# Eight small ScalarE activations in place of VectorE's outer product for the samples' states, with dt's softplus moved into the filter loop

## The chip, the cores and the metric

The kernel runs on all 8 cores of one Trainium2 chip. Each core does one prompt sequence of 2048 tokens and 16 of the 128 sample tokens; the cores don't exchange anything. The metric is the device time of the slowest core in microseconds, as the median of several executions.

## The reference

One layer of a hybrid decoder. Cut to what matters here:

```
u = x * (1 + scale1) + shift1;  proj = u @ w_in  -> conv group [B|C|h] and SSM group [z|xBC|dt]
xBC -> causal conv (4 taps) + SiLU -> x, B, C
dt = softplus(dt_raw + dt_bias);  a = -exp(a_log)
prompt:  chunks of 128 tokens:  acs = cumsum(dt * a);  y = ((C B^T) * exp(segment sums)) (x dt)
         + C exp(acs) S;   S = S * exp(acs_end) + B^T (x dt exp(acs_end - acs))
sample:  S = S * exp(dt * a) + (x dt) outer B;   y = S . C      (one token, S is 1024 x 128)
y = (y + D x) * silu(z), normed; conv group: norm(B * conv3(C * h)); both @ w_out, LayerNorm, MLP
```

The outputs hold the sample states S too (16 per core, 0.52 MB each).

## The kernel before

The program is written by hand for each of the five engines: TensorE (PE), ScalarE (ACT), VectorE (DVE), GpSimd (POOL) and SyncE (SP), which only issues DMAs. Semaphores order them; an engine runs its list strictly in order, so whatever stands behind a waiting instruction waits too. `A(...)` is an activation (line 647), `tt`, `ts` and `stt` are VectorE's two-tensor, tensor-scalar and fused operations (lines 960, 964, 968), `mm` is a group of matmuls (line 42). Features lie on the partitions.

Stages: the adaLN product and u (to 76 us), the filter (to 180 us), the samples' stage (to 298 us), 16 chunks of the prompt's scan (to about 610 us), then the output product, LayerNorm, MLP and LayerNorm.

**The filter** (lines 315 to 341, 678 to 695, 1015 to 1036): 24 units, each one of 12 channel blocks by one half of the tokens (`UNITS`). PE multiplies w_in (16 matmuls of 128x512 into one of three PSUM buffers; in 12 of the units also the samples' 16 columns, `mm_xs`). ACT copies PSUM to `pre`, makes the first tap `ctmp` from it, and applies SiLU to the unit before (`silu_of`). DVE does the other three taps (`stt`, semaphore `tap`). In units 4 to 19 PE also makes dt's columns for one chunk, in unit 20 those of the samples. In unit 22 DVE adds dt's bias (`spA`) and finishes the samples' taps (5, 6, 7), for which ACT copies the last product to `nscs_sb`. The six activations of the two softplus (log(1 + exp(-|v|)), prompt `spB` and samples `t2s`) run behind the loop, and DVE's maxima and sums behind them. `dtS` is expanded from heads to channels by eight small fp32 matmuls (line 342).

**Before the samples** (lines 696 to 763, 1037 to 1061): `W1` (dt * a and its negative) and `W2` (log dt) are copied twice by POOL (lines 1430, 1433); PE makes the cumulative sums (`P_CUM`); ACT takes `acs`, `Ecol`, `dec` and `wst` from them; `dAch` is the samples' exp(dt * a). PE's `sum_rows` adds W1 and W2 into rows, which `split_rows` (ACT) and `rest_rows` (DVE) split into three bf16 parts `AA`. `z_chunk(i)` multiplies z for chunk i; `silu_z(i)` (ACT) writes it to one of two buffers `zst` and issues its store to `zscr`.

**The samples** (lines 1063 to 1083): for each of 16, ACT makes `rhsj` (`row_j`), PE spreads the sample's B and C over all partitions in PSUM bank 4 or 5 (`rows_j`), POOL decays the state (line 1437), and DVE does four operations on 128x1024: the outer product into `T1s`, its addition to the state, the product with C, and the sum. The states are in four buffers `Stb`: SP stores state j behind its addition and loads state j+3 once sample j-1 is read and its store has landed (lines 1558 to 1564). At j = 5 POOL issues the load of `SEL` and four loads of w_ada. In the order of the code ACT does `silu_z(i)`, then `row_j(i)`; PE `z_chunk(i)`, then `rows_j(i-1)`.

**Chunk 0** begins behind them: PE waits for the last sample's sum and two memsets, ACT, DVE and POOL each for the stores of all 16 states, since the scan's buffers (`xTb`, `xdtw`, `CBm`, `Lh`, `Mq`) lie over `Stb`.

```
dve.wait_ge(p_bcj, j + 1)
tt(T1v, Bv, xv, ALU.mult).then_inc(v_st, 1)          # 128x1024, the outer product
dve.wait_ge(l_sd, j + 1)                             # POOL's decay
tt(St2, St2, T1s, ALU.add).then_inc(v_st, 1)
tt(T1v, St..., Cv, ALU.mult).then_inc(v_st, 1)
dve.tensor_reduce(out=ysm[:, :, j], ...).then_inc(v_st, 1)
```

## Time and profile before

| | us |
|---|---|
| median of 3 runs | 1253.85 |
| profiled execution | 1256.99 |
| its span, slowest core (7) | 1255.4 |
| spans of the 8 cores | 1245.9 to 1255.4 |
| mean granted TensorE clock | 0.96 |
| PE, DVE, ACT, POOL busy | 1082.8, 770.2, 536.3, 328.4 |
| DMA moved | 110.90 MB, mean 88 GB/s |

All rows are of core 7, in microseconds from the start of its span. In a timeline a row has start, duration, engine, line, operation, output<-input, shapes and a count (several of a kind may be merged); in brackets the idle time ahead of it and who ended it. "In a group" means busy time in total and mean ns of one, then idle time and its releasers. A row of stretches has the stretch, its length, the busy time and count of PE, weight loads, DVE, ACT and POOL, then PE's granted clock (1.00 is 2.4 GHz, 0.50 is 1.2), the DMA engines' busy share and GB/s.

### The profile page before, as it was taken

What the parts mean: (1) busy time and instruction counts of PE and PEld (TensorE: products, weight loads), DVE (VectorE), ACT (ScalarE), POOL (GpSimd) and SP (SyncE); (2) the same over time, 40 slices, a digit from 0 to 9 for tenths busy, and PEclk for the clock granted to TensorE, in tenths of its full rate; (3) what the DMA queues carried; (4) which work ended last, traced back from release to release, by engine and by line L of the source; (5) the groups of instructions that cost most, each with busy time, mean ns of one, the idle gap of its engine ahead of it and who ended that gap; (6) DMA issues with size and microseconds to landing.
All of it is one profiled execution on the core that took longest, in us unless ns stands there. A gap on an engine that the chain in (4) does not pass through costs nothing.

```text
span 1255.4 us, 21190 instructions; the slowest of 8 cores (1245.9 to 1255.4 us)
## 1 busy us (share of the span) xinstructions
PE 1082.8 (86%) x7097; PEld 538.0 (43%) x7097; DVE 770.2 (61%) x1065; ACT 536.3 (43%) x846; POOL 328.4 (26%) x358
## 2 busy tenths in 40 slices
PE   0079979785999999899699999999999999999974
PEld 0034444232554554454344444444444444444443
DVE  1079976786788889888525557444444344444685
ACT  0077765321566566666316556301310230033565
POOL 1112123242556655554332230000000000001531
PEclk9999988996999999999899999999999999999996
DMA  9991044992356554331650040321222222221123
GB/s 227 229 187 30 1 77 155 250 298 98 61 118 110 102 117 77 69 78 35 191 199 1 1 79 6 68 34 35 43 42 35 35 34 47 38 35 20 43 92 135
DMA packets 32696, 110.90 MB, mean 88 GB/s; under 512 B 4112, under 2 KB 6800, under 8 KB 31104
## 3 DMA queue, kind: packets, MB, share of 16 engines
q0 software_dynamic: 17952, 48.18, 22.8%
q1 hardware_dynamic: 12336, 52.99, 13.1%
q10 hardware_dynamic: 2304, 8.39, 1.9%
q8 instruction: 60, 0.98, 0.3%
q14 instruction: 44, 0.36, 0.1%
HBM read 128.88 MB, written 28.83 MB: 126 GB/s over the span
## 4 chain that ended last, share of the span: by engine, by line
PE 54%; DVE 21%; issue 8%; DMA 8%; ACT 7%; DVEq 1%; POOL 0%; ACTq 0%; POOLq 0%; SPq 0%
PE PS L42 52%; DVE s_R L968 11%; DVE s_R L960 7%; ACT s_R L647 6%; DMA s_WR<-w_ada 5%; DMA nss<-s_R 1%; DMA s_U<-woutb 1%; DMA s_R<-sts 1%; DVE s_R L1083 1%; PE PS L538 1%; DVE s_U L965 1%; PE PS L454 1%; DVE s_U L960 1%; ACT s_small L647 0%; ACT s_U L647 0%
## 5 line engine op out<-in xcount | busy, mean ns | idle before, releaser
L42 PE MATMUL PS<-s_R,s_WR 128*128 128x512 bf16 (+2 forms) x3024 | 533.0, 335 | 3.5 <-DVE s_R L960 1.7
L42 PEld LDWEIGHTS PS<-s_R,s_WR 128*128 128x128 bf16 x3024 | 253.7, 98 | 278.8 <-issue 5.8
L42 PE MATMUL PS<-s_U,s_WR 128*128 128x512 bf16 (+1 forms) x1440 | 282.1, 342 | 19.2 <-ACT s_R L647 10.5
L647 ACT ACTIVATE s_U<-PS 128x512 f32<-128x512 f32 (+1 forms) x171 | 83.7, 509 | 307.4 <-PE PS L42 304.6
L968 DVE SCALAR_TENSOR_TENSOR s_R<-PS,s_mod,s_R 128x512 f32<-128x512 f32 (+1 forms) x168 | 121.1, 723 | 145.2 <-PE PS L42 145.1
L647 ACT ACTIVATE s_R<-PS 128x1024 f32<-128x1024 f32 (+4 forms) x207 | 151.7, 755 | 111.0 <-PE PS L42 52.0
L42 PEld LDWEIGHTS PS<-s_U,s_WR 128*128 128x128 bf16 x1440 | 118.9, 98 | 143.0 <-issue 29.9
L960 DVE TENSOR_TENSOR s_R<-PS,s_U 128x512 bf16<-128x512 f32 (+1 forms) x160 | 91.4, 586 | 126.6 <-ACT s_U L647 126.5
L968 DVE SCALAR_TENSOR_TENSOR s_R<-s_R,s_vecs 128x1024 f32<-128x1024 f32 (+1 forms) x96 | 127.7, 1330 | 38.2 <-ACT s_R L647 33.8
L960 DVE TENSOR_TENSOR s_R<-PS,s_R 128x512 f32<-128x512 f32 (+1 forms) x162 | 122.1, 792 | 24.9 <-PE PS L42 17.6
L1470 POOL TENSOR_TENSOR s_R<-s_R 128x512 bf16<-128x512 f32 x64 | 102.4, 1600 | 130.2 <-DVE s_R L1183 68.8
L42 PE MATMUL PS<-s_R,s_U 128*128 128x512 bf16 (+1 forms) x496 | 108.0, 373 | 2.5 <-ACT s_R L647 2.5
L647 ACT ACTIVATE s_R<-s_R 128x512 f32<-128x512 f32 (+5 forms) x91 | 76.3, 842 | 54.6 <-DVE s_R L960 53.5
L647 ACT ACTIVATE s_R<-s_R,s_vecs 128x1024 bf16<-128x1024 f32 (+1 forms) x64 | 73.4, 1148 | 32.1 <-DVE s_R L968 19.7
L1521 POOL TENSOR_TENSOR s_U<-s_U,s_R 128x512 f32<-128x512 f32 (+1 forms) x53 | 61.4, 1159 | 94.0 <-DVE s_R L968 93.2
L960 DVE TENSOR_TENSOR s_R<-s_R 128x1024 f32<-128x1024 f32 (+5 forms) x56 | 66.4, 1207 | 14.9 <-POOL s_R L1437 7.2
L647 ACT ACTIVATE s_U<-s_R 128x512 bf16<-128x512 f32 (+1 forms) x72 | 41.1, 579 | 79.3 <-DVE s_R L968 54.6
L42 PEld LDWEIGHTS PS<-s_R,s_U 128*128 128x128 bf16 x496 | 45.7, 101 | 66.9 <-issue 21.3
L298 POOL DMA_DIRECT2D s_WR<-w_down x16 | 8.5, 529 | 219.0 <-PE PS L42 204.8
L42 PE MATMUL PS<-s_cTb,s_WR 128*128 128x17 bf16 x384 | 12.3, 172 | 60.3 <-DMA s_WR<-w_ada 60.3
L647 ACT ACTIVATE s_R<-s_U,s_vecs 128x512 f32<-128x512 f32 (+1 forms) x72 | 54.2, 760 | 13.9 <-DVE s_U L960 13.0
L968 DVE SCALAR_TENSOR_TENSOR s_R<-s_R,s_small,s_vecs 128x512 bf16<-128x512 f32 x32 | 55.2, 1764 | 2.2 <-ACT s_small L647 2.2
(161 smaller groups left out, 853.8 us busy)
## 6 DMA issues: line engine op xcount, KB each, us to landing
s_R<-x SPq DMA_DIRECT2D x8, 2048.0 KB, 20.5
s_WR<-w_in POOLq DMA_DIRECT2D x36, 256.0 KB, 9.0
s_R<-sts SPq DMA_DIRECT2D x16, 512.0 KB, 7.8
zscr<-s_R ACTq DMA_DIRECT2D x16, 512.0 KB, 6.3
nss<-s_R SPq DMA_DIRECT2D x16, 512.0 KB, 4.6
s_WR<-w_ada POOLq DMA_DIRECT2D x32, 256.0 KB, 6.0
s_R<-zscr SPq DMA_DIRECT2D x16, 512.0 KB, 4.3
s_WR<-w_up POOLq DMA_DIRECT2D x16, 512.0 KB, 5.2
```

Of the source, the lines that this page charges most:

```text
L42: last = pe.matmul(out, lhsT=l, rhs=m, start=(i == 0), stop=(i == len(pairs) - 1))
L298: pool.dma_start(out=slot(slot_m(b)).rearrange("p k c -> p (k c)"), in_=(w_up_d if kind == "u" else w_down_d)[q * 4 + n]).then_inc(d_w[slo ...
L454: last = pe.transpose(out=pbb[0][:, kx * 128:(kx + 1) * 128], in_=ymix[:, 8 + kx, ch], identity=identb[:])
L538: pe.matmul(pb[6][:, 0:n], lhsT=ones, rhs=lsum[:, 0:n], start=True, stop=True).then_inc(L["p_mean"], 1)
L647: A = lambda out, in_, func=AF.Copy, **kw: act.activation(out=out, in_=in_, func=func, **kw)
L960: return dve.tensor_tensor(out=out, in0=in0, in1=in1, op=op)
L965: return dve.tensor_scalar(out=out, in0=in0, scalar1=s1, scalar2=s2, op0=op0, op1=op1)
L968: return dve.scalar_tensor_tensor(out=out, in0=in0, scalar=s, in1=in1, op0=op0, op1=op1)
L1083: dve.tensor_reduce(out=ysm[:, :, j], in_=T1s.rearrange("p (k n) -> p k n", n=128), axis=AX.X, op=ALU.add).then_inc(v_st, 1)
L1470: pool.tensor_tensor(out=Mq[q], in0=Lh[q % 2].rearrange("p (h t) -> p h t", t=128), in1=bc(CBm[c % 2][:, q // 2, :].unsqueeze(1), [128, 4, ...
L1521: pool.tensor_tensor(out=lsum[:, 0:n], in0=X1(0, t0, n) if kk == 1 else lsum[:, 0:n], in1=X1(kk, t0, n), op=ALU.add).then_inc(L["l_sum"], 1)
```

## The change

The sample's outer product goes to ACT (`outer(j)`, eight activations of 128x128 with a per-partition scale) for samples 4 to 15, into two buffers `OutB`; samples 0 to 3 stay on DVE (`NOLD`). DVE's state addition reads it, and POOL's decay of a state waits for the addition of the sample before. dt's products move to units 4 to 12, the expansion to unit 18, the softplus on ACT to unit 21 and on DVE to unit 22. Behind the filter the order on ACT, PE and DVE changes. The scan's buffers change places, so that each engine waits in chunk 0 for one of the four store semaphores only, at its first use; part of chunk 0's work is put ahead of the last sample's end, and `load_conv(1)` is issued in chunk 0. Only changed lines are shown, with their indentation cut.

Semaphore numbers, buffers:

```diff
-P_DT, P_DTS, P_DTX, P_BCT, P_CUM, P_ROWS, P_ZS, P_SN, P_QS = 1, 2, 3, 4, 6, 7, 9, 10, 11
+P_DTS, P_DT, P_DTX, P_BCT, P_CUM, P_ROWS, P_ZS, P_SN, P_QS = 1, 2, 3, 4, 6, 7, 9, 10, 11
...
-a_aa, v_aa, a_z, l_w = (sem(n) for n in ("a_aa", "v_aa", "a_z", "l_w"))
+a_aa, v_aa, a_z, l_w, a_ou = (sem(n) for n in ("a_aa", "v_aa", "a_z", "l_w", "a_ou"))
...
-Mq = [r2b(i * 256, 512).rearrange("p (h s) -> p h s", s=128) for i in range(4)]
+xTb = [r2b(i * 512, 1024) for i in range(2)]
...
-xTb = [r2b(2048 + i * 512, 1024) for i in range(2)]
-xdtw = r2b(3072, 1024)
-CBm = [r2f(3584 + i * 256, 256).rearrange("p (g s) -> p g s", s=128) for i in range(2)]
+xdtw = r2b(2048, 1024)
+CBm = [r2f(2560 + i * 256, 256).rearrange("p (g s) -> p g s", s=128) for i in range(2)]
+Mq = [r2b(3072 + i * 256, 512).rearrange("p (h s) -> p h s", s=128) for i in range(4)]
...
+OutB = [r2f(10752 + i * 1024, 1024) for i in range(2)]
+NOLD = 4
+st_add = lambda j: 4 * j + 2 if j < NOLD else 4 * NOLD + 3 * (j - NOLD) + 1
+st_mul = lambda j: st_add(j) + 1
+st_all = lambda j: st_add(j) + 2
```

PE:

```diff
-    if 4 <= u < 20:
-      c = u - 4
-      if c == 0:
-        pe.wait_ge(d_wdt, 16)
-        pe.wait_ge(modv, 1)
-      last = mm(pe, pb[6][:, c * 16:(c + 1) * 16], [(Uv[:, kk, c * 128:(c + 1) * 128], wdt[:, kk, :]) for kk in range(8)])
-      if c == 15:
+    if u == 4:
+      pe.wait_ge(d_wdt, 16)
+      pe.wait_ge(modv, 1)
+      mm(pe, pb[6][0:16, 256:272], [(wdt[:, kk, :], Uv[:, kk, T:NTOK]) for kk in range(8)]).then_inc(p_prep, 1)
+    if 5 <= u < 13:
+      for c in (2 * (u - 5), 2 * (u - 5) + 1):
+        last = mm(pe, pb[6][:, c * 16:(c + 1) * 16], [(Uv[:, kk, c * 128:(c + 1) * 128], wdt[:, kk, :]) for kk in range(8)])
+      if u == 12:
...
-    if u == 20:
-      mm(pe, pb[6][0:16, 256:272], [(wdt[:, kk, :], Uv[:, kk, T:NTOK]) for kk in range(8)]).then_inc(p_prep, 1)
-  pe.wait_ge(a_prep, A_DTS)
-  pe.wait_ge(sp_dve, 1)
-  pe.wait_ge(d_selh, 16)
-  for k in range(8):
-    last = pe.matmul(pb[6][:, 256 + k * 16:256 + (k + 1) * 16], lhsT=selh[0:16, k * 128:(k + 1) * 128], rhs=dtS, start=True, stop=True)
-  last.then_inc(p_prep, 1)
+    if u == 18:
+      pe.wait_ge(a_prep, A_DTS)
+      pe.wait_ge(sp_dve, 1)
+      pe.wait_ge(d_selh, 16)
+      for k in range(8):
+        last = pe.matmul(pb[6][:, 256 + k * 16:256 + (k + 1) * 16], lhsT=selh[0:16, k * 128:(k + 1) * 128], rhs=dtS, start=True, stop=True)
+      last.then_inc(p_prep, 1)
...
-      pe.wait_ge(v_st, 4 * (j - 2) + 3)
+      pe.wait_ge(v_st, st_mul(j - 2))
...
-  pe.wait_ge(tap, 72)
...
-    last = pe.transpose(out=pb[5][0:16, k * 128:(k + 1) * 128], in_=xcs[:, 8 + k, :], identity=ident)
+    last = pe.transpose(out=pb[7][0:16, k * 128:(k + 1) * 128], in_=xcs[:, 8 + k, :], identity=ident)
...
+  z_chunk(2)
+  pe.wait_ge(tap, 72)
+  rows_j(0)
+  rows_j(1)
...
-  pe.wait_ge(ac_dve, 1)
+  pe.wait_ge(ac_dve, 2)
...
-  rows_j(0)
-  rows_j(1)
-  z_chunk(2)
...
-  pe.wait_ge(v_st, 4 * NS)
...
-  pe.wait_ge(g_dve, 2)
...
+    else:
+      pe.wait_ge(v_st, st_mul(NS - 1))
...
+    else:
+      pe.wait_ge(g_dve, 1)
...
+    if c == 0:
+      pe.wait_ge(g_act, 1)
```

ACT:

```diff
-    if u == 22:
-      act.wait_ge(p_prep, P_DTS)
+    if u == 14:
+      act.wait_ge(p_prep, P_DT)
...
+    if u == 21:
+      A(spB, spA, AF.Abs).then_inc(sp_act, 1)
+      act.wait_ge(sm_dve, 1)
+      A(t2s, t1s, AF.Abs).then_inc(sm_act, 1)
+      act.wait_ge(sp_act, 1)
+      A(spB, spB, AF.Exp, scale=-1.0).then_inc(sp_act, 1)
+      act.wait_ge(sm_act, 1)
+      A(t2s, t2s, AF.Exp, scale=-1.0).then_inc(sm_act, 1)
+      act.wait_ge(sp_act, 2)
+      A(spB, spB, AF.Ln, bias=1.0).then_inc(sp_act, 1)
+      act.wait_ge(sm_act, 2)
+      A(t2s, t2s, AF.Ln, bias=1.0).then_inc(sm_act, 1)
...
+    if u == 23:
+      act.wait_ge(mm_xs, 12)
+      A(nscs_sb[:, :, :, 2], pb[7][:, 0:192].rearrange("p (k j) -> p k j", j=NS)).then_inc(a_prep, 1)
...
-  act.wait_ge(mm_xs, 12)
-  A(nscs_sb[:, :, :, 2], pb[7][:, 0:192].rearrange("p (k j) -> p k j", j=NS)).then_inc(a_prep, 1)
-  silu_of(23)
...
-  act.wait_ge(sp_dve, 1)
-  A(spB, spA, AF.Abs).then_inc(sp_act, 1)
-  act.wait_ge(sp_act, 1)
-  A(spB, spB, AF.Exp, scale=-1.0).then_inc(sp_act, 1)
-  act.wait_ge(sp_act, 2)
-  A(spB, spB, AF.Ln, bias=1.0).then_inc(sp_act, 1)
-  act.wait_ge(sm_dve, 1)
-  A(t2s, t1s, AF.Abs).then_inc(sm_act, 1)
-  act.wait_ge(sm_act, 1)
-  A(t2s, t2s, AF.Exp, scale=-1.0).then_inc(sm_act, 1)
-  act.wait_ge(sm_act, 2)
-  A(t2s, t2s, AF.Ln, bias=1.0).then_inc(sm_act, 1)
-  act.wait_ge(ac_dve, 4)
-  A(W2[:, :, 0, 16:32], ldt.rearrange("p (c h) -> p c h", h=16), AF.Ln).then_inc(ac_act, 1)
-  act.wait_ge(sm_dve, 4)
-  A(dAch, dAch, AF.Exp).then_inc(sm_act, 1)
-  act.wait_ge(p_prep, P_BCT)
-  A(BCtok[0:16, :], pb[5][0:16, :]).then_inc(sm_act, 1)
...
-    act.wait_ge(sm_act, 5)
+    act.wait_ge(sm_act, 4)
...
+    else:
+      act.wait_ge(silu, 23 + i)
...
+  def outer(j):
+    act.wait_ge(p_bcj, j + 1)
+    if j >= NOLD + 2:
+      act.wait_ge(v_st, st_add(j - 2))
+    else:
+      act.wait_ge(p_prep, P_ROWS + 1)
+    for k in range(8):
+      last = A(OutB[j % 2][:, k * 128:(k + 1) * 128], pb[4 + j % 2][:, (k // 4) * 128:(k // 4 + 1) * 128], scale=xdts[:, k, j:j + 1])
+    last.then_inc(a_ou, 1)
+  silu_z(0)
+  act.wait_ge(p_prep, P_BCT)
+  A(BCtok[0:16, :], pb[7][0:16, :]).then_inc(sm_act, 1)
...
+  silu_of(23)
+  silu_z(1)
+  act.wait_ge(sm_dve, 4)
+  A(dAch, dAch, AF.Exp).then_inc(sm_act, 1)
+  act.wait_ge(ac_dve, 4)
+  A(W2[:, :, 0, 16:32], ldt.rearrange("p (c h) -> p c h", h=16), AF.Ln).then_inc(ac_act, 1)
...
-  silu_z(0)
-  silu_z(1)
...
+  outer(4)
...
+    if i >= 6:
+      outer(i - 1)
+  outer(15)
...
-    if c == 0:
-      act.wait_ge(g_dve, 5)
-      A(sqs.rearrange("p k j -> p (k j)"), gs[:].rearrange("p k j -> p (k j)"), AF.Square).then_inc(g_act, 1)
...
-        for i in range(4):
-          act.wait_ge(d_nss[i], 64)
+        act.wait_ge(d_nss[0], 64)
...
+      if c == 0:
+        act.wait_ge(v_st, st_add(NS - 1))
...
+      if c == 0:
+        act.wait_ge(d_nss[1], 64)
...
+      if c == 0:
+        act.wait_ge(g_dve, 5)
+        A(sqs.rearrange("p k j -> p (k j)"), gs[:].rearrange("p k j -> p (k j)"), AF.Square).then_inc(g_act, 1)
```

DVE:

```diff
-    if u == 22:
+    if u == 14:
...
+    if u == 19:
+      dve.wait_ge(p_prep, P_DTX)
+      tt(t13, pb[6][:, 256:384].rearrange("p (k j) -> p k j", j=NS), bc(vecs[:, V_DTBCH:V_DTBCH + 8].unsqueeze(2), [128, 8, NS]), ALU.add).then_inc(sm_dve, 1)
...
-  dve.wait_ge(p_prep, P_DTX)
-  tt(t13, pb[6][:, 256:384].rearrange("p (k j) -> p k j", j=NS), bc(vecs[:, V_DTBCH:V_DTBCH + 8].unsqueeze(2), [128, 8, NS]), ALU.add).then_inc(sm_dve, 1)
-  dve.wait_ge(sp_act, 3)
-  ts(spA, spA, 0.0, op0=ALU.max).then_inc(sp_dve, 1)
-  dve.wait_ge(sp_dve, 2)
-  tt(dtall, spA, spB, ALU.add).then_inc(sp_dve, 1)
-  dve.wait_ge(sp_dve, 3)
+      dve.wait_ge(sp_act, 3)
+      ts(spA, spA, 0.0, op0=ALU.max).then_inc(sp_dve, 1)
+      dve.wait_ge(sm_act, 3)
+      ts(t1s, t1s, 0.0, op0=ALU.max).then_inc(sm_dve, 1)
+      dve.wait_ge(sp_dve, 2)
+      tt(dtall, spA, spB, ALU.add).then_inc(sp_dve, 1)
+      dve.wait_ge(sm_dve, 2)
+      tt(k2(dtch), t1s, t2s, ALU.add).then_inc(sm_dve, 1)
+      dve.wait_ge(sp_dve, 3)
+      ts(ldt, dtall, 2.0 ** -60, op0=ALU.max).then_inc(ac_dve, 1)
+      dve.wait_ge(sm_dve, 3)
+      tt(dAch, dtch, bc(anegch[:, :].unsqueeze(2), [128, 8, NS]), ALU.mult).then_inc(sm_dve, 1)
+  dve.wait_ge(a_prep, A_XCS)
+  tt(xdts, xcs[:, 0:8, :], dtch, ALU.mult).then_inc(sm_dve, 1)
...
+  dve.wait_ge(silu, 24)
...
-  ts(ldt, dtall, 2.0 ** -60, op0=ALU.max).then_inc(ac_dve, 1)
...
-  dve.wait_ge(ac_dve, 1)
+  dve.wait_ge(ac_dve, 2)
...
-  dve.wait_ge(sm_act, 3)
-  ts(t1s, t1s, 0.0, op0=ALU.max).then_inc(sm_dve, 1)
-  dve.wait_ge(sm_dve, 2)
-  tt(k2(dtch), t1s, t2s, ALU.add).then_inc(sm_dve, 1)
-  dve.wait_ge(sm_dve, 3)
-  tt(dAch, dtch, bc(anegch[:, :].unsqueeze(2), [128, 8, NS]), ALU.mult).then_inc(sm_dve, 1)
-  dve.wait_ge(a_prep, A_XCS)
-  tt(xdts, xcs[:, 0:8, :], dtch, ALU.mult).then_inc(sm_dve, 1)
-  dve.wait_ge(ac_act, 4)
-  tt(wst, acs, pb[6][:, 256:512], ALU.subtract).then_inc(ac_dve, 1)
...
-    if j == 0:
-      dve.wait_ge(sm_dve, 5)
-    dve.wait_ge(p_bcj, j + 1)
+    St2 = St.rearrange("p k n -> p (k n)")
...
-      dve.wait_ge(v_st, 4 * j)
-    tt(T1v, Bv, xv, ALU.mult).then_inc(v_st, 1)
-    dve.wait_ge(v_st, 4 * j + 1)
+      dve.wait_ge(v_st, st_all(j - 1))
+    if j < NOLD:
+      if j == 0:
+        dve.wait_ge(sm_dve, 5)
+      dve.wait_ge(p_bcj, j + 1)
+      tt(T1v, Bv, xv, ALU.mult).then_inc(v_st, 1)
+      dve.wait_ge(v_st, 4 * j + 1)
+    else:
+      dve.wait_ge(a_ou, j - NOLD + 1)
...
-    St2 = St.rearrange("p k n -> p (k n)")
-    tt(St2, St2, T1s, ALU.add).then_inc(v_st, 1)
-    dve.wait_ge(v_st, 4 * j + 2)
+    tt(St2, St2, T1s if j < NOLD else OutB[j % 2], ALU.add).then_inc(v_st, 1)
+    dve.wait_ge(v_st, st_add(j))
...
-    dve.wait_ge(v_st, 4 * j + 3)
+    dve.wait_ge(v_st, st_mul(j))
...
+  dve.wait_ge(ac_act, 4)
+  tt(wst, acs, pb[6][:, 256:512], ALU.subtract).then_inc(ac_dve, 1)
...
+  dve.wait_ge(v_aa, 4)
+  dve.memset(Sbf, 0.0).then_inc(g_dve, 1)
...
-  dve.wait_ge(v_st, 4 * NS)
+  dve.wait_ge(v_st, st_all(NS - 1))
...
-  dve.memset(Sbf, 0.0).then_inc(g_dve, 1)
...
-  dve.wait_ge(v_st, 4 * NS)
...
-        for i in range(4):
-          dve.wait_ge(d_nss[i], 64)
+        dve.wait_ge(d_nss[2], 64)
```

POOL:

```diff
-  load_conv(1)
...
-  pool.wait_ge(sm_act, 4)
+  pool.wait_ge(sm_act, 5)
...
+    if j > NOLD:
+      pool.wait_ge(v_st, st_add(j - 1))
...
-  pool.wait_ge(v_st, 4 * NS)
-  pool.wait_ge(g_dve, 2)
+  pool.wait_ge(v_st, st_add(NS - 1))
...
-        for i in range(4):
-          pool.wait_ge(d_nss[i], 64)
+        pool.wait_ge(d_nss[3], 64)
...
+    if c == 0:
+      pool.wait_ge(g_dve, 2)
+      load_conv(1)
```

SP:

```diff
-    sp.wait_ge(v_st, 4 * j + 2)
+    sp.wait_ge(v_st, st_add(j))
...
-      sp.wait_ge(v_st, 4 * (j - 1) + 3)
+      sp.wait_ge(v_st, st_mul(j - 1))
```

## Rows read from the trace of the kernel before

**Rows 1.** The page: the chain that ended last, share of the span by engine
```profile
PE 54%; DVE 21%; issue 8%; DMA 8%; ACT 7%; DVEq 1%; POOL 0%; ACTq 0%; POOLq 0%; SPq 0%
```

**Rows 2.** The chain in order of time, samples: start us, us, what
```profile
227.35 13.06 DMA nss<-s_R
240.48 12.24 DMA s_R<-sts
```

**Rows 3.** Who waited for whom, 172 to 325 us: total, times, longest
```profile
POOL s_R L1437 <- DMA s_R<-sts: 62.9, 12, 17.5
```

**Rows 4.** Busy time by stretch; last three: granted clock, DMA share, GB/s
```profile
223.30:245.90 22.60, 18.66 (x73) 7.10 (x72) 17.79 (x15) 6.98 (x8) 4.64 (x6) 1.00 1.01 230
245.90:284.70 38.80, 28.37 (x156) 11.45 (x156) 32.26 (x25) 10.75 (x13) 15.70 (x8) 0.89 0.96 301
```

**Rows 5.** Timeline of DVE: AA's rows behind sample 0, sample 4's outer product
```profile
203.77 2.35 DVE L960 TENSOR_TENSOR s_R<-PS,s_R 96x1024 f32<-96x1024 f32 x2 [5.93 <-ACT s_R L647]
...
224.66 1.23 DVE L960 TENSOR_TENSOR s_R<-PS,s_R 128x1024 f32<-128x1024 f32 x1
```

**Rows 6.** Groups by shape, ACT, 178 to 300 us
```profile
L647 ACT ACTIVATE s_R<-PS 128x128 f32<-128x128 f32 x1 | 0.3, 277 | 1.2 <-PE PS L42 1.2
```

**Rows 7.** Timeline of ACT in the filter: start us, us, operation, idle before
```profile
161.55 1.01 ACT L647 ACTIVATE s_R<-PS 128x1024 f32<-128x1024 f32 x1
162.76 1.15 ACT L647 ACTIVATE s_R<-s_R,s_vecs 128x1024 f32<-128x1024 f32 x1 [0.20 <-ACT s_R L647]
...
165.52 1.01 ACT L647 ACTIVATE s_R<-PS 128x1024 f32<-128x1024 f32 x1
```

**Rows 8.** Timeline of ACT behind the filter: softplus, first two rows
```profile
181.21 1.28 ACT L647 ACT_TABLE_LOAD   x1
182.50 1.92 ACT L647 ACTIVATE s_R<-s_R 128x256 f32<-128x256 f32 x5
...
188.05 1.33 ACT L647 ACTIVATE s_R<-s_R,s_cst 16x512 f32<-16x512 f32 x2
```

**Rows 9.** Timeline of ACT in the samples: one z SiLU and row
```profile
223.55 1.02 ACT L647 ACTIVATE s_R<-PS 128x1024 f32<-128x1024 f32 x1 [1.05 <-PE PS L42]
...
225.13 0.72 ACT L647 ACTIVATE s_R<-s_R,s_cst 16x512 f32<-16x512 f32 x1 [0.56 <-ACT s_R L647]
```

**Rows 10.** Timeline of POOL: first four decays and the last one
```profile
188.14 8.50 POOL L1437 TENSOR_TENSOR s_R<-s_R 128x1024 f32<-128x1024 f32 x4
...
286.48 1.91 POOL L1437 TENSOR_TENSOR s_R<-s_R 128x1024 f32<-128x1024 f32 x1 [4.71 <-DMA s_R<-sts]
```

**Rows 11.** Timeline of DVE: end of sample 15 and start of chunk 0
```profile
296.83 1.22 DVE L1083 TENSOR_REDUCE s_R<-s_R 128x8 f32<-128x1024 f32 x1
298.40 0.91 DVE L1110 MEMSET s_R<- 128x1024 f32 x1 [0.35 <-DVE s_R L1083]
...
303.33 1.23 DVE L960 TENSOR_TENSOR s_R<-s_R 128x1024 bf16<-128x1024 bf16 x1 [1.87 <-ACT s_R L647]
...
308.68 1.29 DVE L960 TENSOR_TENSOR s_R<-PS,s_R 128x512 f32<-128x512 f32 x2 [1.44 <-PE PS L42]
```

**Rows 12.** Groups by shape, DVE, 178 to 300 us: the samples' add
```profile
L960 DVE TENSOR_TENSOR s_R<-s_R 128x1024 f32<-128x1024 f32 x16 | 23.5, 1469 | 9.8 <-POOL s_R L1437 7.2 <-DVE s_R L960 2.6
```

**Rows 13.** Timeline of DVE, filter and the softplus behind it
```profile
160.32 2.66 DVE L968 SCALAR_TENSOR_TENSOR s_R<-s_R,s_vecs 128x1024 f32<-128x1024 f32 x2
...
183.53 0.29 DVE L964 TENSOR_SCALAR s_R<-s_R 128x256 f32<-128x256 f32 x1 [4.01 <-ACT s_R L647]
```

**Rows 14.** Timeline of PE: dt product, unit, head expansion, z product at low clock
```profile
99.25 0.34 PE L42 MATMUL PS<-s_wdt,s_U 128*128 128x16 bf16 x8
...
160.55 3.61 PE L42 MATMUL PS<-s_U,s_WR 128*128 128x512 bf16 x16 [0.17 <-DVE s_R L968]
...
172.89 3.11 PE L342 MATMUL PS<-s_small,s_R 16*128 16x16 f32 x16 [4.57 <-DVE s_R L960]
...
193.69 4.51 PE L42 MATMUL PS<-s_R,s_U 128*128 128x512 bf16 x12 [2.54 <-ACT s_R L647]
```

4 lines of the change are left out of this document (2 added, 2 removed).

## The prediction

> **What bounds the kernel now.** I read the chain first. Over the whole span it is mostly TensorE (PE) with a share of VectorE (DVE) [rows 1]; the change touches only the stretch from 80 to 325 us, so I followed the chain there. It runs through DVE in the filter, then through the sixteen samples. Inside these it goes once through transfers: a state's store takes 13.06 us and the next load 12.24 us before the chain is back on DVE [rows 2]. The table of waits says the same: GpSimd (POOL), which decays each state, waits 62.9 us in twelve places for loads [rows 3]. So the samples have two limits close together, DVE's four operations and the DMA engines. By the stretches, the DMA share is 1.01 from 223.3 to 245.9 us (the late weights and SEL are loaded there too, and only 230 GB/s move), and 0.96 at 301 GB/s up to 284.7 us [rows 4]. The reader is to see that an average DMA share near a quarter hides a stage in which it is full.
>
> **Sixteen samples on DVE.** The operation that leaves DVE takes 1.23 us [rows 5] and 0.10 to the next: 1.32 us for each of 12 samples, 15.9 us in all. DVE's sample falls from 5.3 to 3.97 us. In its place ScalarE (ACT) gets eight activations a sample. None like them is in the trace. A 128x128 read of PSUM took 277 ns [rows 6]; a pointer for the scale adds 0.14 us (1.15 against 1.01 for 128x1024) [rows 7]; two neighbours overlap by 0.11 us (two of 0.72 in 1.33) [rows 8, 9]. So 0.31 us each, 2.5 for eight; bounds are 0.17 (no surcharge) and 0.72 (as the 16x512 one), 1.4 and 5.8 us for eight. ACT's round of z SiLU, its store's issue and the row's copy is 1.58 us to the copy's start [rows 9] and 0.61 more. ACT's new round is 4.7 us, 4.75 with its waits. Behind the outer product stands the next z SiLU; PE's next-but-one z product waits for that, but PE's own round (a z product at 3.6 and a row at 1.05) is shorter. So by engines alone the round would be 4.75 us, set by ACT.
>
> The transfers don't shrink. Each round moves a state in, a state out and a z tile out, 0.52 MB each, 1.57 MB. At 301 GB/s and a share of 0.96, a full DMA moves 313, so a round needs 5.0 us. Done from the other side: from 223.3 us to the last load's landing the DMA engines were full but for 4% of the last 38.8 us, 1.6 us [rows 4]; before that samples 1 to 3 run, which keep four operations and AA's waits, so their unused part stays. I take back 1.6 us, and 0.8 for a share slightly above 1. The last load landed at 286.4, where POOL's last decay begins [rows 10]; with these and the 1.0 us of the next part it lands at 283. Behind it now stand the decay (2.0) and DVE's add, product and sum (3 x 1.32), so the samples end at 289.1 instead of 298.05 (296.83 + 1.22) [rows 11]. **Gain 9 us**: 3.4 by the load and 5.6 because DVE no longer lags behind it. Decays wait for the add of the sample before; the add costs 1.47 us on average [rows 12] against 1.22 for the sum of as many elements [rows 11], as it met decays. That is 0.25 x 11 = 2.7 us off DVE, which here has room anyway: counted as nothing, 2.7 if DVE led.
>
> **Filter and prelude.** The 4.01 us for which DVE stood before the softplus' maximum [rows 13] go. In their place ACT does both softplus halves between the copy and the first tap of unit 21. In a unit of 3.97 us (ACT's copies at 161.55 and 165.52) the tap starts 2.44 after DVE's start at 160.32 and ends at 3.59 [rows 7, 13], so ACT has 0.4 us to spare. It gets two Abs (0.5), a table load (1.28) and four activations (about 1.2), by the five that took 1.92 and the load [rows 8]: 2.9, so the tap is ready 2.3 us late. Then SiLU needs its table back, 1.28 us more, and unit 22 is 2.9 us late in all. DVE's moved small operations cost the same inside as outside; a 1.4 us wait for the samples' last tap goes. PE's dt product is doubled in units 5 to 12: 0.34 each [rows 14], 0.31 behind others; three in a row with a sample product delay PE by 0.9, later 1.5 at most, and a unit is finished 1.3 to 1.5 us before ACT reads it (PE 160.55 plus 3.61 [rows 14], ACT's copy at 165.52). Hidden, 0.5 us if not. The head expansion took 3.11 us [rows 14] after an idle PE; at full clock in unit 18 half of that, hidden too, 1.5 us if not.
>
> Behind the filter (now ending near 182.3, 3 us later) ACT holds the last SiLU, a z SiLU, a second pair of table loads and dA's exponential before W2's logarithm. POOL's decays stand behind the copies of W2, so the first begins at 188.3, as before (188.14) [rows 10]. wst's subtraction moves behind sample 0, and the PE sums of the rows wait for it to about 196.4. PE stands idle for some 10 us before, so they start at the lower clock: a z product that began like that took 5.37 us where one takes 3.6 [rows 14], and the sums get 1.6 us longer. DVE's rows, which waited 5.93 us to 203.77 [rows 5], come at 202.8. Gain 1.0 us, already in the load above; bounds -3 (both hidden PE terms and ACT's order exposed) and +4 (the whole old wait).
>
> The Trainium skill, "ScalarE: Activation LUTs", section "What ACT_TABLE_LOAD costs", gives 1.28 us for a load and a drain of 1.38 for each switch. By that the two added in the filter would cost some 2.8 us more; the row of the load has nothing of it, as it begins 0.08 us after the Abs and is followed at once.
>
> **Start of chunk 0.** Before, everything waited for the last sample, both memsets and all four stores. From the end of the sums to the first conv product was 10.6 us (298.05 to 308.68) with two waits for ACT and PE [rows 11]. Now PE's transposes, one conv product, the first segment and CB stand ahead of sample 15's end. They use the 6 to 9 us in which PE was idle. Left on DVE: a memset to 1.3 us, three small ones to 2.4, xdtw 1.23 and CBm 0.42: 3.8 us with overlaps. That is 6.8 us less; the later wait for po gives a few tenths. **Gain 7 us**, bounds 2 (if the store of sample 15, which Mq now waits for, lands late) and 8.5. POOL issues three loads (1.7 us) between its first weighting and the decay; the second weighting still ends about when PE wants it, at most 1.7 us lost. load_conv(1) is needed two chunks later. The square of the samples is behind the first exponential and waits for DVE's three small ones, which end before DVE's xdtw: free.
>
> **Sum.** 9 + 7 = 16 us off the profiled execution's 1256.99 (span 1255.4), 1241.0. That execution is 3.1 us over the median of the runs; the same 16 us off the median give 1237.9, forecast 1238. Behind chunk 0 PE is busy throughout and nothing has room, so the gain is passed on in full.
>
> **Rivals.**
> *A, forecast:* DMA full, round of 5.0 us: 1238, chance 0.50.
> *B, transfers give way:* with more outstanding they move as in the best single stretches and ACT's 4.75 us round leads from sample 4's add at 223.7 (1.0 earlier than the old outer product at 224.66 [rows 5], which is gone from DVE): 0.5 + 11 x 4.75 gives the last add at 276.5 and the end at 280.5. 17.5 + 7 = 24.5 us: 1229. For it: the share isn't at 1 all the time. Against: 12 to 13 us for a transfer when several are out [rows 2]. Chance 0.18. The Trainium skill, "DMA: Bandwidth & Descriptors", section "Where 436 GB/s comes from", puts the limit per core at about 358 GB/s; by it a round needs 4.4 us and this rival would hold, whereas the 38.8 us row has 301.
> *C, the store-to-load turn decides:* a buffer's load waits for its store, and 13.06 + 12.24 us [rows 2] recur, so the old pace from sample 4's add (1.40 behind 224.66, 72 us to the end) stays but for the last sample's 1.3 us. Gain 3.7 + 7 = 10.7: 1243. Against: it happened only beside the late weights. Chance 0.20.
> *D, slower:* the eight small activations cost what the 16x512 one does, 0.72 each. ACT's round is 8.0 us, the last add at 312, the end at 316: 18 us later, 7 given back, 1265. It begins to be a loss at a round of 7.0, 0.6 us each. For it: short operations pay mostly their fixed part. Against: 277 ns for the very shape [rows 6]. Chance 0.05.
> *E, table switches stall the filter:* if ACT's pipe must empty ahead of each of the two in the filter, by a long activation of 1.15 each [rows 7], 2.3 us go: 1240. Against: the 0.08 us. The drain that the Trainium skill gives ("What ACT_TABLE_LOAD costs") would be of this kind. Chance 0.07.
>
> **Numbers.** Range 1227 to 1247: B's low end to C's and the prelude's -3. Only D and tails are left out. 2% of 1253.85 is 25 us, about what a measurement of this kernel can tell from no change; the line is at 1228.8. Faster by more: most of B lies just above it, so 0.13. Slower by more: 0.02. Within: 0.85.
>
> **What would show it.** Right: a step of 2 to 3 us in DVE's filter at units 21 and 22, four table loads up to sample 15; rounds of about 5.0 us between adds from sample 5 with DVE waiting for ACT or POOL and a DMA share near 1; the last sum ending near 289; 4 us from it to the first conv product. Wrong: rounds of 4.7 (B), or 5.4 and more with ACT idle (C); outer products of over 3 us (D); the last part wrong if POOL or ACT wait for a store, or PE's idle time merely moves to behind CB.

## The result, and the profile after

The changed kernel takes 1242.24 us (median of 4 runs, 1242.0 to 1243.22) against 1253.85; the ratio is 0.991, interval 0.9891 to 0.9929: 11.6 us less, within 2%. Forecast was 1238, range 1227 to 1247. The profiled execution took 1243.22 us, span 1241.7, against 1256.99 and 1255.4: 13.8 us less. The kernel before, run again beside the experiments in four more jobs, had medians of 1255.5 to 1256.1, so 1253.85 lies low among its own repeats. Where one execution's slowest core would mislead, I took the mean over the eight cores of the moment at which the same instruction starts or ends. Executions in which a die was in the chip's slower state, at a lower granted clock, are left out of the times, and of three profiles in which some cores were (x2, x6, x11) only the others are read for what follows the samples.

Moments in us from the span's start, means over 8 cores. "Rows": DVE's first operation on AA's rows. "Samples": end of sample 15's sum. "Conv": first conv product on DVE. "Chunk 1": its CBm copy.

| kernel | filter ends | rows | last decay | samples | conv | chunk 1 | span |
|---|---|---|---|---|---|---|---|
| before | 178.5 | 203.3 | 285.4 | 296.9 | 306.8 | 325.3 | 1251.1 |
| after | 180.6 | 201.8 | 282.2 | 288.1 | 291.8 | 312.0 | 1237.9 |
| difference (before rounding) | +2.1 | -1.4 | -3.2 | -8.8 | -14.9 | -13.4 | -13.2 |

The gain is made by sample 15's sum (8.8) and on the way to the first conv product (6.2 more); 1.6 are given back between the first conv product and chunk 1 (20.1 us instead of 18.5). From there to the end nothing changes. The profiled execution of the kernel before was a long one: over all executions the mean span falls from 1249.5 (34 of them, in the four other jobs) to 1237.6 (four), 12.0 us. The page's chain after, by engine:

```profile
PE 55%; DVE 18%; DMA 10%; issue 9%; ACT 7%; POOL 1%; DVEq 0%; ACTq 0%; SPq 0%; POOLq 0%
```

Against [rows 1] DVE has 3 points less and DMA 2 more: the lag of DVE behind the last load is shorter, and the loads stay. Who waited for whom, after, 172 to 325 us (total, times, longest):

```profile
POOL s_R L1470 <- DMA s_R<-sts: 49.6, 8, 18.2
...
DVE s_R L988 <- POOL s_R L1470: 18.5, 7, 5.5
...
ACT s_R L656 <- DMA zscr<-s_R: 9.2, 3, 4.4
```

POOL still waits for loads ([rows 3] had 62.9 in twelve places), and DVE waits for POOL in turn: 18.5 us of idle time on the engine from which 12 operations were taken. The two stretches of [rows 4], after (start:end, length, busy time of PE, PEld, DVE, ACT, POOL, granted clock, DMA share, GB/s):

```profile
223.30:245.90 22.60, 19.75 (x70) 7.49 (x72) 15.59 (x13) 13.12 (x34) 8.43 (x8) 0.92 1.01 258
245.90:284.70 38.80, 33.48 (x170) 13.82 (x174) 24.72 (x21) 26.77 (x78) 13.78 (x8) 0.84 1.01 302
```

The DMA engines are now full from end to end: on this core the second stretch moved 301 GB/s at a share of 0.96 and moves 302 at 1.01. DVE is busy 24.7 us instead of 32.3 and ACT 26.8 instead of 10.8. Timeline of DVE after (start us, us, operation, idle before): filter, prelude, two adds, the end of the samples and chunk 0.

```profile
165.63 2.67 DVE L996 SCALAR_TENSOR_TENSOR s_R<-s_R,s_vecs 128x1024 f32<-128x1024 f32 x2 [2.14 <-ACT s_R L656]
...
170.30 2.67 DVE L996 SCALAR_TENSOR_TENSOR s_R<-s_R,s_vecs 128x1024 f32<-128x1024 f32 x2 [0.61 <-ACT s_R L656]
...
189.07 2.85 DVE L988 TENSOR_TENSOR s_R<-s_R 128x1024 f32<-128x1024 f32 x1 [4.10 <-POOL s_R L1470]
...
202.76 2.35 DVE L988 TENSOR_TENSOR s_R<-PS,s_R 96x1024 f32<-96x1024 f32 x2 [6.82 <-ACT s_R L656]
...
248.75 1.22 DVE L988 TENSOR_TENSOR s_R<-s_R 128x1024 f32<-128x1024 f32 x1 [5.54 <-POOL s_R L1470]
...
256.69 1.23 DVE L988 TENSOR_TENSOR s_R<-s_R 128x1024 f32<-128x1024 f32 x1 [4.06 <-POOL s_R L1470]
...
288.96 1.22 DVE L1114 TENSOR_REDUCE s_R<-s_R 128x8 f32<-128x1024 f32 x1
290.53 0.91 DVE L1145 MEMSET s_R<- 128x1024 f32 x1 [0.35 <-DVE s_R L1114]
...
292.40 1.23 DVE L988 TENSOR_TENSOR s_R<-s_R 128x1024 bf16<-128x1024 bf16 x1
293.54 0.42 DVE L1215 COPY s_R<-PS 128x256 f32<-128x256 f32 x1
293.88 1.28 DVE L988 TENSOR_TENSOR s_R<-PS,s_R 128x512 f32<-128x512 f32 x2
...
299.97 5.14 DVE L996 SCALAR_TENSOR_TENSOR s_R<-s_R,s_vecs 128x1024 f32<-128x1024 f32 x2 [1.68 <-ACT s_R L656]
```

The softplus costs the filter 2.14 + 0.61 us. Sample 0's add waits 4.10 us for the first decays, and the rows still wait, 6.82. Adds wait for POOL, which waits for loads. From the last sum (end 290.18) to the first conv product there are 3.7 us with no wait for another engine. Core 7 before took 10.6 ([rows 11]; the mean is 9.9) with three, of which [rows 11] leaves out the one for CBm:

```profile
306.82 0.42 DVE L1183 COPY s_R<-PS 128x256 f32<-128x256 f32 x1 [2.26 <-PE PS L473]
```

And then, a few lines on, two conv taps take 5.14 us. The row merges two that are quite unequal; taken one by one they are:

```profile
299.97 3.75 DVE L996 SCALAR_TENSOR_TENSOR s_R<-s_R,s_vecs 128x1024 f32<-128x1024 f32 x1 [1.68 <-ACT s_R L656]
```

```profile
303.82 1.28 DVE L996 SCALAR_TENSOR_TENSOR s_R<-s_R,s_vecs 128x1024 f32<-128x1024 f32 x1
```

Before, the same two took 3.63 us in all, the first 1.42.

POOL's timeline after over the same end (same columns):

```profile
284.29 1.91 POOL L1470 TENSOR_TENSOR s_R<-s_R 128x1024 f32<-128x1024 f32 x1 [3.43 <-DMA s_R<-sts]
...
294.17 1.27 POOL L1501 TENSOR_TENSOR s_R<-s_R 128x512 bf16<-128x512 f32 x1 [6.41 <-DVE s_R L1215]
295.38 1.66 POOL L1419 DMA_DIRECT2D s_WR<-w_in  x3
297.03 1.94 POOL L1511 TENSOR_TENSOR s_R<-s_R 128x1024 f32<-128x1024 f32 x1
298.89 3.73 POOL L1501 TENSOR_TENSOR s_R<-s_R 128x512 bf16<-128x512 f32 x3
```

The last decay begins when its load lands, at 284.29 on this core (282.2 in the mean), and the samples end 5.9 us later: decay, add, product, sum, and nothing else. The three issues of 1.66 us push three weightings together at 298.89. The first tap starts among them and ends 1.1 us after the last.

PE stands behind the taps. Its timeline after, and its row of stretches for the 3 us that follow:

```profile
305.99 0.38 PE L42 MATMUL PS<-s_R 128*128 128x512 bf16 x1 [3.54 <-DVE s_R L988]
306.21 3.25 PE L42 MATMUL PS<-s_U,s_WR 128*128 128x512 bf16 x8
```

```profile
306.60:309.60 3.00, 3.00 (x14) 1.26 (x13) 0.64 (x1) 1.06 (x1) 0.00 (x0) 0.50 1.01 114
```

PE stood idle for 3.54 us and then runs at a granted clock of 0.50, 1.2 GHz: the eight matmuls take 3.25 us, which at 2.4 GHz take 1.89 (x3 below). All eight cores have such a low stretch between the first conv product and chunk 1, where before two had one: 19.7 us on these two, 18.1 on the other six. So two things gave back the 1.6 us, the tap and the clock; the experiments take them apart.

ACT's timeline after (same columns): table load, first outer product, and a z SiLU that waits for a store.

```profile
162.00 1.28 ACT L656 ACT_TABLE_LOAD   x1
163.30 1.12 ACT L656 ACTIVATE s_R<-s_R 128x256 f32<-128x256 f32 x4
...
219.16 2.17 ACT L656 ACTIVATE s_R<-PS,s_R 128x128 f32<-128x128 f32 x8
...
243.54 1.02 ACT L656 ACTIVATE s_R<-PS 128x1024 f32<-128x1024 f32 x1 [4.38 <-DMA zscr<-s_R]
```

### The profile page after: what moved, and what is told of

It reads as the page before. It is cut to its first block, busy times and chain, and to the rows that moved or that the text cites. A ratio compares the mean times of both kernels' runs of the same rounds, so it can differ in the third digit from the quotient of the medians.

```text
span 1241.7 us, 21182 instructions; the slowest of 8 cores (1231.7 to 1241.7 us)
## 1 busy us (share of the span) xinstructions
PE 1075.6 (87%) x6984; PEld 538.5 (43%) x7097; DVE 753.8 (61%) x1053; ACT 561.7 (45%) x944; POOL 329.3 (27%) x358
## 4 chain that ended last, share of the span: by engine, by line
PE 55%; DVE 18%; DMA 10%; issue 9%; ACT 7%; POOL 1%; DVEq 0%; ACTq 0%; SPq 0%; POOLq 0%
PE PS L42 53%; DVE s_R L996 11%; ACT s_R L656 6%; DVE s_R L988 5%; DMA s_WR<-w_ada 5%; DMA nss<-s_R 3%; DMA s_R<-sts 1%; DMA s_U<-woutb 1%; PE PS L547 1%; DVE s_U L993 1%; DVE s_U L988 1%; PE PS L457 1%; POOL s_R L1470 0%; ACT s_small L656 0%; ACT s_U L656 0%
## 5 line engine op out<-in xcount | busy, mean ns | idle before, releaser
L42 PE MATMUL PS<-s_U,s_WR 128*128 128x512 bf16 (+1 forms) x1413 | 276.6, 342 | 24.6 <-ACT s_R L656 10.7
L988 DVE TENSOR_TENSOR s_R<-PS,s_R 128x512 f32<-128x512 f32 (+1 forms) x150 | 107.4, 758 | 22.3 <-PE PS L42 15.3
L988 DVE TENSOR_TENSOR s_R<-s_R 128x1024 f32<-128x1024 f32 (+5 forms) x56 | 63.7, 1160 | 27.7 <-POOL s_R L1470 18.5
L42 PE MATMUL PS<-s_cTb,s_WR 128*128 128x17 bf16 x384 | 12.3, 173 | 58.7 <-DMA s_WR<-w_ada 58.7
## 6 DMA issues: line engine op xcount, KB each, us to landing
s_WR<-w_in POOLq DMA_DIRECT2D x36, 256.0 KB, 10.6
```

The lines of the kernel that those rows point to most:

```text
L42: last = pe.matmul(out, lhsT=l, rhs=m, start=(i == 0), stop=(i == len(pairs) - 1))
L988: return dve.tensor_tensor(out=out, in0=in0, in1=in1, op=op)
```

## The experiments

The theory: the DMA engines set the samples' pace, ACT's outer product has room, the softplus in the filter is nearly neutral, the rest comes from chunk 0's start. Each kernel is the changed one with the edit shown. Times are medians, ratios are against the kernel before in the same job; "samples", "rows" and the like are the table's means, against those of after.

**x1: the outer product of all 16 samples on DVE again** (with it goes the decay's wait for the add before).

```diff
-        NOLD = 4
+        NOLD = 16
...
-            outer(4)
...
-                if i >= 6:
-                    outer(i - 1)
-            outer(15)
```

> The changed kernel with the outer products of all 16 samples on VectorE again (and no ordering of the decays, which goes with it). Theory A (the transfers are full in the samples' stage, ScalarE's outer products help only where VectorE lags behind the last loads): the last load lands within 2 us of where it does in the changed kernel (284.3 on its slowest core), and the last sum ends 5 to 6 us later than there, near 296; time 1247 to 1249. Rival B' (the product's place sets every sample's round): 12 x 1.3 = 16 us later, time near 1258.

1250.23 us, ratio 0.9954 (0.9937 to 0.9971). Timelines of POOL and of DVE in x1:

```profile
286.25 1.91 POOL L1466 TENSOR_TENSOR s_R<-s_R 128x1024 f32<-128x1024 f32 x1 [5.05 <-DMA s_R<-sts]
```

```profile
292.06 1.22 DVE L984 TENSOR_TENSOR s_R<-PS,s_R 128x1024 f32<-128x1024 f32 x1 [0.17 <-DVE s_R L1110]
293.46 1.22 DVE L984 TENSOR_TENSOR s_R<-s_R 128x1024 f32<-128x1024 f32 x1 [0.17 <-DVE s_R L984]
...
296.46 1.22 DVE L1110 TENSOR_REDUCE s_R<-s_R 128x8 f32<-128x1024 f32 x1
```

The last decay starts at 282.4 in the mean, after's 282.2, but the samples end at 295.1, 6.9 us later (5 to 6 were expected, and a time of 1247 to 1249). Each operation of DVE waits only for the one before it, and DVE comes last by its own length: the last load's decay is done at 288.16 and the last sum ends at 297.68. Twelve operations of 1.32 us left DVE and 6.9 us came of it, because the loads allow no more. Shown: the outer product's move is worth DVE's lag behind the last load, not DVE's time. Shown too: the load itself, 3.2 us earlier than before the change, owes at most 0.3 us to that move, as it is 3.0 us earlier with all of DVE's operations in place.

**x4: the stores of the new states nearly taken away.** From sample 4 on only 64 of 1024 columns are stored, so 15/16 of twelve states are missing from the output.

```diff
-                sp.dma_start(out=nss_d[j], in_=flat(Stb[j % 4]))...
+                w_ = 1024 if j < 4 else 64
+                sp.dma_start(out=nss_d[j][:, 0:w_], in_=flat(Stb[j % 4])[:, 0:w_])...
```

> The changed kernel with the stores of the states of samples 4 to 15 cut to their first 64 of 1024 columns: it leaves out 15/16 of these twelve states of the output, nothing else. Theory A (the DMA engines are full): a round falls from 1.57 MB to 1.08 MB, 3.5 us of transfers, so ScalarE's 4.3 to 4.7 us round leads; the last sum ends near 280 to 283 instead of 290, time 1232 to 1235. Rival (latencies of single transfers or the engines' order set the pace): the adds' round stays over 5.3 us, the last sum moves by less than 3 us, time 1239 or more.

1237.93 us, ratio 0.9859 (0.9843 to 0.9875), above the 1232 to 1235 expected; samples end 6.3 us earlier, at 281.9, as expected. The stretches of x4, core 4 (columns as above):

```profile
223.30:245.90 22.60, 21.14 (x77) 7.99 (x80) 15.39 (x13) 15.46 (x41) 10.01 (x9) 0.95 0.96 228
245.90:284.70 38.80, 33.87 (x186) 14.53 (x188) 29.95 (x25) 27.09 (x73) 13.83 (x9) 0.89 0.69 202
```

With the share down to 0.69 all but one of the last six adds follow each other in 4.1 to 4.6 us: ACT's round, predicted at 4.75 for the rival in which transfers give way. Transfers were the bound of the samples; here they no longer are. What this run doesn't separate is their volume from the turn of a buffer: a short store also lets the next load start sooner. For the volume speaks the DMA share, which in the changed kernel is 0.98 to 1.02 on all eight cores from 245.9 to 280 us.

**x8: the decay's wait for the add before taken out.**

```diff
-                if j > NOLD:
-                    pool.wait_ge(v_st, st_add(j - 1))
```

> The changed kernel without the wait of GpSimd's decay for the addition of the sample before (a decay needs only its own state's load). Theory A (VectorE has room in the stage, so meetings of decay and addition cost nothing, and an ungated decay can be early): additions of 1.6 to 2.9 us come back in some samples, the last sum stays within 1 us, time 1241.5 to 1243. Rival (the gate holds decays up): 1 to 3 us faster. Second rival (the meetings are on the path): 1 to 3 us slower.

1241.64 us, ratio 0.9894 (0.9874 to 0.9914); samples end 0.5 us earlier, the mean add is 1350 ns over the cores instead of 1327. What changes is the decays, POOL's timeline in x8:

```profile
262.48 2.88 POOL L1468 TENSOR_TENSOR s_R<-s_R 128x1024 f32<-128x1024 f32 x1 [1.22 <-DMA s_R<-sts]
...
276.75 2.47 POOL L1468 TENSOR_TENSOR s_R<-s_R 128x1024 f32<-128x1024 f32 x1 [2.14 <-DMA s_R<-sts]
```

Some take 2.4 to 2.9 us, where after's on this core take 1.91 to 1.97 from sample 5 on. The wait keeps the two apart and is worth nothing that can be seen here, as both engines have room.

**x2: both softplus halves behind the filter again** (ACT's block and DVE's).

```diff
-                if u == 21:
...
+            A(spB, spA, AF.Abs).then_inc(sp_act, 1)
...
```

> The changed kernel with the softplus of ScalarE and its VectorE operations moved back behind the filter loop. Theory A (moving it only changed the place of the wait): the filter ends near 178, 2.8 us earlier, VectorE waits about 4 us behind it, and the first rows operation comes 1 to 3 us later than in the changed kernel (202.8), since dA's exponential shares one table load again; time 1242 to 1245. Rival (the whole old wait of 4 us was gained): rows 4 us or more later, time 1246 or more. Rival (the two added table loads cost more than the wait): faster than the changed kernel.

1245.43 us, ratio 0.9922 (0.9902 to 0.9943). The filter ends 4.4 us earlier (176.1), and then DVE waits, its timeline in x2:

```profile
181.59 0.43 DVE L987 TENSOR_TENSOR s_R<-s_R,s_aneg 128x256 f32<-128x256 f32 x1 [3.91 <-ACT s_R L656]
```

The rows were expected 1 to 3 us later and come 0.5 earlier, at 201.3; the samples end 0.7 later, and the mean span of the six cores read is 0.7 longer. By the table the move is worth nothing up to the rows; the ratios' intervals overlap. A small gain isn't excluded.

**x3: wst's subtraction ahead of sample 0.**

```diff
-            sample(0)
             dve.wait_ge(ac_act, 4)
             tt(wst, acs, pb[6][:, 256:512], ALU.subtract).then_inc(ac_dve, 1)
+            sample(0)
```

> The changed kernel with wst's subtraction put ahead of sample 0 on VectorE instead of behind it. Theory (the prelude's gain stayed small because TensorE's row sums wait for this subtraction, which stands behind an addition that waits for the decay): the row sums start near 187.5 instead of 195, the 6.8 us for which VectorE waits for the rows go, and the first loads of the samples are issued some 7 us earlier; the DMA engines were idle then, so the samples end 5 to 7 us earlier: 1236 to 1238. Rival (the transfers of the later samples swallow it): the last sum moves by less than 2 us, 1241 to 1242.

1235.98 us, ratio 0.9844 (0.983 to 0.9859). DVE's timeline in x3:

```profile
185.96 0.42 DVE L988 TENSOR_TENSOR s_R<-s_R,PS 128x256 f32<-128x256 f32 x1 [3.48 <-ACT s_R L656]
...
195.01 2.34 DVE L988 TENSOR_TENSOR s_R<-PS,s_R 96x1024 f32<-96x1024 f32 x2
```

The subtraction runs at 185.96 instead of behind sample 0, and the 6.82 us wait of the rows is gone: they come 6.6 us earlier, the samples end 6.0 earlier and the span 7.3. A whole stage bound by transfers moves earlier by nearly what its start does.

The other 1.3 us come behind it, 0.9 of them in chunk 0, and there this run separates tap and clock. PE on its core 3:

```profile
296.41 0.38 PE L42 MATMUL PS<-s_R 128*128 128x512 bf16 x1 [3.53 <-DVE s_R L988]
296.62 1.89 PE L42 MATMUL PS<-s_U,s_WR 128*128 128x512 bf16 x8
```

The tap is as slow as after's and PE's idle time is the same, but the granted clock stays at 1.00. On the two such cores the way from the first conv product to chunk 1 is 18.7 us; on the four with the slow tap and a low stretch it is 19.6 to 20.4, after's 19.7 to 20.4.

**x5: the last w_ada loads at sample 14 instead of 5**, out of the time in which the DMA engines are full. SEL stays at 5.

```diff
                 if j == 5:
...
+                if j == 14:
                     for i in range(4):
                         load_home(6 + i, w_ada2_d[i])
```

> The changed kernel with the four w_ada loads for chunk 0 issued by GpSimd at sample 14 instead of sample 5. Theory (from 223 to 246 us the transfers are full with little moved, as these casting loads take the DMA engines from the states; they delay every later state load): the states of samples 6 to 9 land earlier, the 5.5 and 4.1 us for which VectorE waits at samples 8 and 9 shrink, the last sum comes 4 to 7 us earlier and the time is 1235 to 1238, unless chunk 0 waits for the loads. Rival (the same bytes cost the same wherever they stand, since the last samples then share the engines with them, or chunk 0 waits for them): 1241 to 1244.

1238.74 us, ratio 0.988 (0.9844 to 0.9915). The stretches of x5 (columns as above), then who waited for whom in it, behind the samples:

```profile
223.30:245.90 22.60, 22.60 (x90) 8.68 (x87) 17.72 (x15) 17.48 (x50) 8.85 (x6) 1.00 0.99 278
245.90:284.70 38.80, 31.15 (x174) 13.49 (x174) 26.86 (x24) 24.72 (x65) 14.95 (x12) 0.85 0.98 270
```

```profile
POOL s_R L1502 <- DMA nss<-s_R: 9.0, 1, 9.0
```

The first stretch moves 278 GB/s instead of 258 (274 to 301 over the cores instead of 233 to 261), and the samples end 6.4 us earlier. The start of chunk 0 is 0.9 us longer: the last state's store now shares the engines with the weights, and POOL waits for it. Behind that 1.8 us are gained that have nothing to do with the samples, as seven of eight cores keep the full clock in chunk 0. In all the mean span is 7.4 shorter; the time lies just above the 1235 to 1238 expected.

**x7: the start of chunk 0 as before** (everything waits for the last sample and the stores).

```diff
+            pe.wait_ge(v_st, st_all(NS - 1))
+            pe.wait_ge(g_dve, 2)
...
-                        act.wait_ge(d_nss[0], 64)
+                        for i in range(4):
+                            act.wait_ge(d_nss[i], 64)
```

> The changed kernel with TensorE waiting for the last sample's sum and both memsets before chunk 0, and ScalarE for all four store semaphores, as before the change. Theory (TensorE's work ahead of the last sum is what shortened the start): from the last sum to the first conv product 8 to 10 us instead of 3.7, time 4 to 6 us longer, 1246 to 1248. Rival (VectorE's own chain sets the start): under 5 us, time 1243 or less.

1247.47 us, ratio 0.9956 (0.9926 to 0.9985). DVE's timeline in x7:

```profile
292.34 1.22 DVE L991 TENSOR_TENSOR s_R<-s_R 128x1024 bf16<-128x1024 bf16 x1 [1.83 <-ACT s_R L658]
296.04 0.42 DVE L1218 COPY s_R<-PS 128x256 f32<-128x256 f32 x1 [2.48 <-PE PS L478]
297.90 1.29 DVE L991 TENSOR_TENSOR s_R<-PS,s_R 128x512 f32<-128x512 f32 x2 [1.44 <-PE PS L42]
```

The waits of [rows 11] are back: 9.1 us to the first conv product instead of 3.7. But the span grows by only 3.9 of the 5.4, because chunk 0 from there to chunk 1 takes 18.3 instead of 20.1. The loads stand where after has them, yet the first tap takes 1.43 us, as it starts 1 us later and falls mostly between two weightings, and one core of eight has a low stretch of the clock instead of eight.

**x6: the w_in loads behind the weightings of chunk 0's first group**, for the tap's share.

```diff
-                    load_conv(1)
...
+                if c == 0:
+                    load_conv(1)
```

> The changed kernel with the three loads for conv block 1 issued by GpSimd behind all four weightings of chunk 0 instead of behind the first. Theory (these 1.7 us of issue delay the decay and the weightings and are why chunk 0 takes 1.4 us longer from its first conv product to the next chunk than before): that piece shrinks from 20.2 to about 18.6 us and the time falls by 1 to 1.5 us. Rival (TensorE and the exponentials set that piece): no change, 20 us.

1244.44 us, ratio 0.9919 (0.9891 to 0.9947). On cores 0 to 3 conv to chunk 1 takes 17.1, 18.7, 17.2 and 17.1 us, where after's mean is 20.1. DVE and POOL in x6, core 2 (timelines):

```profile
299.62 3.63 DVE L996 SCALAR_TENSOR_TENSOR s_R<-s_R,s_vecs 128x1024 f32<-128x1024 f32 x2 [1.68 <-ACT s_R L656]
```

```profile
296.90 1.28 POOL L1501 TENSOR_TENSOR s_R<-s_R 128x512 bf16<-128x512 f32 x1
298.68 1.28 POOL L1501 TENSOR_TENSOR s_R<-s_R 128x512 bf16<-128x512 f32 x1 [0.51 <-ACT s_R L656]
300.61 1.56 POOL L1501 TENSOR_TENSOR s_R<-s_R 128x512 bf16<-128x512 f32 x1 [0.65 <-ACT s_R L656]
302.12 1.66 POOL L1419 DMA_DIRECT2D s_WR<-w_in  x3
```

Spaced as ACT delivers, the weightings leave the taps at 3.63 us instead of 5.14, the first at 1.42. The core that took 18.7 has a low stretch of the clock. The time itself doesn't tell the edit from after; 1 to 1.5 us less were expected.

**x12: the same loads put behind chunk 1's w_ada loads.**

```diff
-                    load_conv(1)
...
+                if c == 0:
+                    load_conv(1)
```

> The changed kernel with this one edit alone: its three conv loads behind chunk 1's w_ada loads. Theory: from the first conv product to chunk 1 some 18.2 us instead of 20.2, and no wait for w_ada in chunk 1, so 2 us off every core's span and 1240 to 1241. Rival (GpSimd's weightings met VectorE by chance): piece stays at 20.

1242.66 us, ratio 0.9904 (0.9882 to 0.9926), against 1240 to 1241 expected. Conv to chunk 1 is 17.8 us and the mean span 1.6 less than after's: the profile shows the step, the timing can't. With the loads moved and the full clock the way is 17.15 us on five cores here and on three of x6; with a low stretch 18.1 to 19.8. So moving the loads is worth 1.5 us (18.7 to 17.15 at the same clock), and the low stretch cost after 1.4 (18.7 to 20.1). Why the clock falls on some cores and not on others is not shown. It falls more often behind a slow tap: on 27 of 34 cores with a first tap of 3.5 us or more, over all profiles, and on 7 of 28 in the kernel before, x6, x7 and x12.

**x9 and x10: x3, x5 and x6 in one kernel**, w_ada at sample 14 (x9) or 15 (x10).

```diff
-            sample(0)
...
+            sample(0)
...
+                if j == 14:
                     for i in range(4):
                         load_home(6 + i, w_ada2_d[i])
...
-                    load_conv(1)
...
+                if c == 0:
+                    load_conv(1)
```

> The changed kernel with three edits together: wst's subtraction ahead of sample 0, the w_ada loads at sample 14, the conv loads behind the weightings of chunk 0. Singly their mean spans over the cores were 7.3 and 7.4 us under the changed kernel's for the first two, and the third took 2.3 us off the piece from the first conv product to chunk 1. If they add up: 15 to 17 us less, 1226 to 1228. If the transfers' relief is one and the same (the w_ada loads only filled a time in which the engines would be idle with an early start): 9 to 12 us less, 1230 to 1233.

> As the run before, with the w_ada loads at sample 15 instead of 14. Theory (in the run with late w_ada loads the first conv product came 4.6 us behind the last sum instead of 3.7, as GpSimd and VectorE waited for the last states' stores, which shared the engines with these loads): the start goes back to 3.7 to 4 us and the time is 0 to 1 us lower than with 14. Rival (the loads are then late for chunk 0's own product): chunk 0 grows by 1 to 3 us.

x9: 1231.1 us, ratio 0.9809 (0.9796 to 0.9822). x10: 1232.24 us, ratio 0.9817 (0.9804 to 0.9829). Samples end 12.3 and 13.2 us before after's: 6.0 and 6.4 add, as both bring transfers forward. The spans are 12.6 and 13.1 shorter, not the 15 to 17 of the full sum: singly x3, x5 and x6 gain 0.9, 1.8 and 2.6 us between the first conv product and chunk 1, together in x9 only 1.6. The chunk's start is 0.9 us longer in x9, as in x5, and back at 3.7 in x10, where instead a new wait shows, core 6, 296 to 325 us:

```profile
PE PS L42 <- DMA s_WR<-w_ada: 3.4, 3, 1.7
```

Chunk 1's weights now stand behind the w_in loads in POOL's queue.

**x11: x3, w_ada at sample 15, and the w_in loads behind chunk 1's w_ada loads**, to remove that wait.

```diff
-            sample(0)
...
+            sample(0)
...
+                if j == 15:
                     for i in range(4):
                         load_home(6 + i, w_ada2_d[i])
...
-                    load_conv(1)
...
+                if c == 0:
+                    load_conv(1)
```

> As the three edits with the w_ada loads at sample 15, but the conv loads stand behind chunk 1's w_ada loads in GpSimd's queue instead of ahead of them. Theory (in six of eight cores TensorE then waited 2 to 3.4 us in chunk 1 for w_ada, which stood behind the conv loads): the way from chunk 1 to the last weighting falls from 278.3 to 275.2 us as in the changed kernel, the mean span by 3 us, the time to 1229 to 1230. Rival (the loads compete wherever they stand): no change, 1232 to 1233.

1236.77 us, ratio 0.9833 (0.9809 to 0.9857), against 1229 to 1230 expected. Only cores 2 and 3 of its profile can be read, and those took 275.2 and 275.1 us from chunk 1's start to the last weighting. As the theory wants, that is less than x10's mean of 278.2 and equal to after's 275.3; but x10's core 3 had 275.4 without the edit, so two cores are little. Whether the order gains in time stays open: the intervals of x10 and x11 overlap. x9 and x10 are the fastest versions and can't be told apart, where 0 to 1 us in x10's favour was expected: their intervals lie below after's, and x9 is 24.5 us under the kernel before in its job.

## Why the prediction was right and where it was not

**Samples: right in size, and in what stands behind the last load.** Gain 9 predicted, 8.8 measured; landing of the last load at 283, measured 282.2; the end 5.9 us behind it, predicted 6.1. The sum that carried this was not "operations removed times duration" (15.9 us) but "when does the last load land, and what stands behind it". One of its terms came out by luck. "I take back 1.6 us, and 0.8 for a share slightly above 1" wanted the load to come earlier because DVE no longer leaves the DMA engines idle. In x1 DVE keeps its operations and the DMA share from 245.9 to 280 us is 0.91 to 0.98, where before the change it was 0.89 to 0.98, and yet the load lands 3.0 of the 3.2 us earlier. Of these 1.3 are the rows' earlier start; where the rest comes from stays open. The even round of 5.0 us was wrong in detail: eleven rounds from 224.56 to 286.31 average 5.6, with 9.4 and 7.9 us at samples 8 and 9, where w_ada and SEL load, and 4.9 behind them.

**Outer product on ACT:** 2.5 us for eight predicted, 2.09 to 2.17 measured, 0.26 each. One alone takes 349 ns in the mean against the 277 of [rows 6], so the surcharge for the pointer, 0.14 in the prediction, was 0.07. It had no effect, as ACT wasn't the bound.

**Softplus in the filter: its price was right.** 2.9 us late predicted, 2.75 measured; the filter ends 2.1 us later. By x2 the move gains nothing up to the rows, so the prelude's gain isn't its doing. The table load at 162.00 is followed by the next activation 0.02 us behind it and began with the Abs just done; the rival of a stall at each switch falls with that. The Trainium skill, "ScalarE: Activation LUTs", section "What ACT_TABLE_LOAD costs", gives 1.28 us for a load and a drain of 1.38 for each switch. The row has the first and nothing of the second.

**Prelude:** a gain of 1.0 predicted, 1.4 measured in the mean; first decay at 188.3, measured 187.07. The size was about right, and x3 shows what the prediction passed over: it priced the subtraction's new place behind sample 0 and never asked for the price of another one, with which the samples end 6.0 us earlier.

**Start of chunk 0: mis-sized.** 7 us predicted, 6.2 to the first conv product in the mean, less 1.6 behind it. The 3.8 us left on DVE were right (3.7). The 10.6 us of before were one core's and had a third wait that the prediction doesn't count; the mean was 9.9. The step that failed is "POOL issues three loads between its first weighting and the decay; the second weighting still ends about when PE wants it, at most 1.7 us lost". The loss was looked for at PE, and taken as nothing. It was at DVE: the 1.66 us of issues push three weightings together, and the tap beside them took 3.75 us instead of 1.42, which costs 1.5 us of the way to chunk 1 (x6 and x12 take it away by moving the loads alone; in x7 the tap misses the weightings). The second cost, TensorE's clock in chunk 0, has no term in the prediction: 1.4 us on the cores of after, 0.4 in the mean of before. Without both, the way would have been 17.15 us where before it was 18.1 at the full clock.

**The rest is a matter of the base.** Predicted was 16 us, measured in the mean over cores 13.2: 0.2 for the samples, 0.8 for the start and 1.6 behind it account for 2.6 of the 2.8 between them. The time missed by 4.2 us, 1.4 more. The 16 were taken off 1253.85, a median of three; the other jobs' medians are 1255.8 in the mean, off which the 13.2 give 1242.6. As the mean span over all executions fell by 12.0 us and not by the 13.2 of the two profiles, these last terms are good to about 1 us.

**The rivals.** The slow turn from store to load gave 1243, closest to the measured time, and was not what happened: it wanted the old pace from sample 4's add, 72 us to the end less 1.3, and there were 65.6 (224.56 to 290.18). A time that fits a rival's number doesn't confirm its mechanism. Transfers giving way (1229) didn't happen: 302 GB/s at a share of 1.01. The Trainium skill ("DMA: Bandwidth & Descriptors", "Where 436 GB/s comes from") puts the limit per core at about 358 GB/s, by which they would have; the row decides. The slower side, 0.72 us for each small activation, was refuted by 0.26.

## What to carry to other kernels

Where a stage is bound by transfers, work taken off an engine is worth only that engine's lag behind the last transfer; find it by following the last load to the stage's end. The larger gains there lie in starting the transfers earlier (one subtraction moved: samples end 6.0 us earlier) and in keeping other loads out of the full stretch (6.4 us), and the two add. When a start is tightened, look at which operations of POOL come to lie beside DVE's, and at the granted clock behind each new idle time of PE, not only at who waits. And read a merged row one by one before dividing it: 5.14 us for two taps were 3.75 and 1.28.

## What the hardware showed that was not expected

A tap with both inputs in SBUF took 3.75 us beside three back-to-back POOL products and 1.42 with the products spaced; POOL's products stayed at 1.3. The two taps together took 5.14 and 3.63 us (2.67 in the filter, the row at 165.63). The other way round it was POOL that waited: its decay took 1.91 us when kept from DVE's add and up to 2.88 when not (x8).

The same idle time of PE in the same place, 3.5 us, was followed by 1.2 GHz on all eight cores of after and by 2.4 GHz on two of x3, with 3.25 and 1.89 us for the same eight matmuls.

The same full DMA share moves different amounts: 258 GB/s with w_ada and SEL among the states, 278 with SEL alone (x5), 302 behind them. So a share near 1 says that there is no room, and only the rate says how much other transfers cost.
